# Statistics and small columns of the first stage by four column tiles, early projections in a bank of their own, own tokens as one tile of 64

## The edit

The column sums of squares, the 12 small columns and the key norms are each computed with a stationary side of 32 columns, once for each quarter of the 512 tokens, into four column tiles of one bank (`by_quarter`), and then transposed once. The small columns read the raw input and weights times gain, in the place between the input's blocks. 1 / rms is computed as rows, in token quarters. The early narrow projections (Q, FQ, C, B) use a bank `gb[2]` of their own and no longer take a turn in the two others. Wherever the own 64 tokens are stationary they are one column tile of 64 in place of two of 32. The warm-up has 3 products in place of 7. GpSimd no longer splits the narrow weights; it makes the tiles `sel`.

```diff
+EARLY_NARROW = [x for x in EARLY + FILL[0] if x[0] not in WITH_UNITS]
...
-        (diag, rms_row, pr0, pr1, pt, q_tok, qc, yc, ytap, yth, ysg) = overlay(
-            [("diag", [P, NT, P]), ("rms_row", [P, T])],
+        (rn, rms_row, sel, pr0, pr1, pt, q_tok, qc, yc, ytap, yth, ysg) = overlay(
+            [("rn", [P, NT, P]), ("rms_row", [P, T]), ("sel", [P, NT, P])],
...
-        def bank_of(a):
-
-            return gb[a] if a < 2 else acc[a % 2]
+        def bank_of(x):
+
+            if x in EARLY_NARROW:
+                return gb[2]
+            return gb[A[x]] if A[x] < 2 else acc[A[x] % 2]
+
+        def copied(eng, g):
+
+            if (g, 0) in EARLY_NARROW:
+                eng.wait_ge(sig["nev_ok"], EARLY_NARROW.index((g, 0)) + 1)
+            else:
+                read_out(eng, A[g, 0])
+
+        def quarters(b):
+            return b.rearrange("p (t c) -> p t c", c=ROOM)
...
+            sp.dma_start(ws[:, :, :], w_small.rearrange("p (k c) -> p k c", c=ROOM)).then_inc(sig["ws_in"], 16)
...
-            sp.dma_start(ws[:, :, :], w_small.rearrange("p (k c) -> p k c", c=NARROW)).then_inc(sig["ws_in"], 16)
...
-                for j in range(4):
-                    t = own + j % 2 * HALF
-                    pe.matmul(o[HALF * j:HALF * (j + 1), 0:QRT], x[:, t:t + HALF], w[:, j // 2 * QRT:(j // 2 + 1) * QRT],
+                for j in range(2):
+                    pe.matmul(o[OWN * j:OWN * (j + 1), 0:QRT], x[:, own:own + OWN], w[:, j * QRT:(j + 1) * QRT],
                               start=start, stop=False)
                 for j in range(4):
                     mm = pe.matmul(o[HALF * j:HALF * (j + 1), QRT:TILED], x[:, halo:halo + HALF], w[:, j * P:(j + 1) * P],
...
-                a = A[x]
                 for k in range(KT):
                     gap(k)
-                    if k == 0:
-                        bank_free(a)
+                    if k == 0 and x not in EARLY_NARROW:
+                        bank_free(A[x])
+                    if k == 0 and x in EARLY_NARROW and x != EARLY_NARROW[0]:
+                        pe.wait_ge(sig["nev_ok"], EARLY_NARROW.index(x))
...
+            def by_quarter(o, stationary, moving, start, stop):
+
+                for j in range(NT):
+                    mm = pe.matmul(o[HALF * j:HALF * (j + 1), 0:P], stationary, moving[:, j * P:(j + 1) * P], start=start, stop=stop)
+                return mm
+
+            def narrow_columns(k):
+
+                if k == 0:
+                    pe.wait_ge(sig["wsg_ok"], 1)
+                if k % 2 == 0:
+                    pe.wait_ge(xin[k // 2], 16)
...
+                mm = by_quarter(fb[2], ws[:, k, :], x_in[:, k, :], k == 0, k == KT - 1)
+                if k == KT - 1:
+                    mm.then_inc(sig["first_mm"], 1)
+
             def norm_sums():
 
                 pe.wait_ge(sig["cst_in"], 16)
-                pe.wait_ge(sig["xsum_ok"], 2)
+                pe.wait_ge(sig["xsq_dve"], 2)
+                for k in range(KT):
+                    if k == 4:
+                        pe.wait_ge(sig["xsq_act"], 2)
+                    mm = by_quarter(fb[0], ones[:, 0:HALF], x_sq[:, k, :], k == 0, k == KT - 1)
+                mm.then_inc(sig["first_mm"], 1)
+
+            def norm_row():
+
+                pe.wait_ge(sig["rn_ok"], 1)
+                pe.wait_ge(sig["warm_ok"], 2 + NT)
                 for j in range(NT):
-                    for a in range(4):
-                        mm = pe.matmul(fb[0][:, j:j + 1], x_sq[:, a, P * j:P * j + P], ones[:, 0:1], start=a == 0, stop=a == 3)
-                mm.then_inc(sig["rstat_mm"], 1)
-
-            def norm_row():
-
-                pe.wait_ge(sig["diag_ok"], 1)
+                    pe.matmul(fb[1][:, j * P:(j + 1) * P], sel[:, j, :], rn[:, 0, :], start=True, stop=True)
+                pe.transpose(fb[0][:, P:2 * P], rn[:, 0, :], ident).then_inc(sig["first_mm"], 1)
+
+            def narrow_scales():
+
+                pe.wait_ge(sig["col_ok"], 1)
                 for n, c in enumerate((C_NOWN, C_NHALO)):
-                    pe.matmul(fb[0][:, 4 + n:5 + n], cst[:, c, :], rcol, start=True, stop=True)
-                pe.matmul(fb[1][:, :], ones, diag[:, :, :], start=True, stop=True).then_inc(sig["rown_mm"], 1)
+                    mm = pe.matmul(fb[0][:, 2 * P + n:2 * P + n + 1], cst[:, c, :], rcol, start=True, stop=True)
+                mm.then_inc(sig["first_mm"], 1)
...
-                for t in range(NT):
-                    c = H * t + h
-                    mm = pe.matmul(fb[0][:, c:c + 1], sq[:, h, P * t:P * (t + 1)], ones[:, 0:1], start=True, stop=True)
-                mm.then_inc(sig["stat_mm"], 1)
-
-            def narrow_columns():
-
-                pe.wait_ge(sig["ws2_ok"], 2)
-                for k in range(KT):
-                    pe.matmul(fb[2][0:2 * NARROW, :], ws2[:, k, :], xg_h[:, k, :], start=k == 0, stop=False)
-                    mm = pe.matmul(fb[2][0:2 * NARROW, :], ws2[:, k, :], xg_l[:, k, :], start=False, stop=k == KT - 1)
-                mm.then_inc(sig["nar_mm"], 1)
+                by_quarter(fb[0], cst[:, C_HEAD, HALF * h:HALF * (h + 1)], sq[:, h, :], h == 0, h == H - 1).then_inc(sig["stat_mm"], 1)
+
+            def square_turn():
+
+                pe.wait_ge(sig["ss_ok"], 1)
+                pe.transpose(fb[0][:, P:2 * P], rn[:, 1, :], ident).then_inc(sig["stat_mm"], 1)
 
             def narrow_turn():
 
                 pe.wait_ge(sig["nar_ok"], 1)
-                for t in range(NT):
-                    mm = pe.matmul(fb[2][:, NARROW * t:NARROW * (t + 1)], nar[0:2 * NARROW, t * P:(t + 1) * P],
-                                   cst[0:2 * NARROW, C_FOLD, FOLD_NARROW], start=True, stop=True)
-                mm.then_inc(sig["small_mm"], 1)
+                pe.transpose(fb[2][:, P:2 * P], nar[:, 0:P], ident).then_inc(sig["first_mm"], 1)
...
                 def gap(k):
-                    if x == (G_K, 1) and k == 6:
+                    if x == (G_K, 0) and k % 2 == 0:
+                        narrow_columns(k)
+                        narrow_columns(k + 1)
+                    if x == (G_K, 1) and k == 0:
                         norm_sums()
+                    if x == (G_K, 1) and k == 5:
+                        norm_row()
                     if x == (G_Q, 0) and k == 0:
                         pe.wait_ge(sig["xw_ok"], 1)
-                    if x == (G_Q, 0) and k == 6:
-                        norm_row()
-                    if x == (G_K, 2) and k == 0:
-                        narrow_columns()
-                    if x == (G_FQ, 0) and k == 4:
+                    if x == (G_Q, 0) and k == 2:
+                        narrow_scales()
+                    if x == (G_Q, 0) and k == 5:
                         narrow_turn()
-                    if x == (G_V, 2) and k == 4:
+                    if x == (G_V, 2) and k == 2:
                         reverse_columns()
                     for u in range(H):
-                        if x == ((G_K, 3), (G_V, 0), (G_V, 1), (G_V, 2))[u] and k == (4 if u == 3 else 0):
+                        if x == ((G_K, 3), (G_V, 0), (G_V, 1), (G_C, 0))[u] and k == 4:
                             square_sums(u)
+                    if x == (G_V, 2) and k == 4:
+                        square_turn()
...
-            for k in (0, 2, 4, 6):
+            for k in (4, 6):
                 act.activation(x_sq[:, k:k + 2, :], x_in[:, k:k + 2, :], ACT.Square).then_inc(sig["xsq_act"], 1)
-                if k == 2:
-                    for hf in range(2):
-                        hi(1, hf)
+            for hf in range(2):
+                hi(1, hf)
+            act.wait_ge(sig["first_mm"], 1)
+            act.copy(nar[:, 0:P], fb[2][:, 0:P]).then_inc(sig["nar_ok"], 1)
...
+                if u == 2:
+                    evict(G_Q, q_tok)
+                if u == 3:
+                    evict(G_FQ, fq_tok)
...
+            dve.wait_ge(sig["ws_in"], 16)
+            dve.tensor_tensor(ws[:, :, :], ws[:, :, :], prm[:, PRM["g1"]].unsqueeze(2).broadcast_to([P, KT, ROOM]), ALU.mult)\
+               .then_inc(sig["wsg_ok"], 1)
             for k in range(KT):
                 dve.wait_ge(sig["xgh_ok"], k + 1)
                 dve.scalar_tensor_tensor(out=xg_l[:, k, :], in0=x_in[:, k, :], scalar=prm_col("g1", k),
                                          in1=xg_h[:, k, :].bitcast(F32), op0=ALU.mult, op1=ALU.subtract).then_inc(sig["xgl_ok"], 1)
                 if k in (1, 3):
                     (lo_first if k == 1 else lo_second)(0)
+            for k in (0, 2):
+                dve.tensor_tensor(x_sq[:, k:k + 2, :], x_in[:, k:k + 2, :], x_in[:, k:k + 2, :], ALU.mult).then_inc(sig["xsq_dve"], 1)
+            lo(1)
+            dve.wait_ge(sig["first_mm"], 2)
+            link(dve.tensor_scalar(rn[:, 1, :], fb[0][:, 0:P], 1.0 / D, EPS, ALU.mult, ALU.add))
+            rsqrt(rn[:, 0, :], rn[:, 1, :], rn[:, 2, :], sig["rn_ok"])
```

(129 more changed lines are left out.)

## The program it belongs to

```python
def hybrid_mixer(xn, w_in, ...):                  # xn = rmsnorm(x, norm1_g)
    proj = xn @ w_in
    qkv_a, z_a, beta_logit, a_logit, bch, qkv_c, f_logit, gate_logits = split_cols(proj)
    qkv_a = jax.nn.silu(causal_dwconv(qkv_a, conv_qkv))
    qa, ka, va = jnp.split(qkv_a, 3, axis=-1)
    qa, ka, va = l2norm(qa.reshape(hd)), l2norm(ka.reshape(hd)), va.reshape(hd)
    beta = jax.nn.sigmoid(beta_logit)
    g = -jnp.exp(a_log) * jax.nn.softplus(a_logit + dt_bias)
    oa = gated_delta_rule(qa, ka, va, g, beta)
    ...                                           # short convolution, forgetting attention, gates, w_o

def conv_glu_ffn(xn, w_up, conv_ffn, w_down):
    h = causal_dwconv(xn @ w_up, conv_ffn)
    gate, up = jnp.split(h, 2, axis=-1)
    return (jax.nn.silu(gate) * up) @ w_down
```

## Baseline

| what | value |
|---|---|
| median of 3 runs | 416.48 us |
| the profiled execution: its time, its span on the slowest core | 416.79 us, 415.0 us |
| spans of the eight cores | 408.4 to 415.0 us |
| TensorE (PE), VectorE (DVE), ScalarE (ACT) busy | 388.8, 188.4, 98.9 us |
| 40 to 60 us: PE, DVE, ACT busy, DMA share | 20.00, 12.51, 7.66 us, 0.97 |
| 60 to 100 us: the same | 34.75, 27.77, 13.12 us, 0.31 |
| 300 to 415 us: PE busy, DMA share | 104.62 us, 0.76 |

### One profiled run, no edit

One profiled execution on the slowest core, in us unless ns is written; L12 is line 12 of the kernel. 1 busy time (PEld: TensorE's weight loads), 2 busy tenths in 40 slices (PEclk: granted clock), 3 DMA queues, 4 the chain that ended last, 5 costly groups with the idle time before them and its releaser, 6 DMA issues.

```text
span 415.0 us, 9579 instructions; the slowest of 8 cores (408.4 to 415.0 us)
## 1 busy us (share of the span) xinstructions
PE 388.8 (94%) x4210; PEld 263.6 (64%) x4210; DVE 188.4 (45%) x467; ACT 98.9 (24%) x231; POOL 52.7 (13%) x65
## 2 busy tenths in 40 slices
PE   8699998978999999898999999999979999999992
PEld 3485687757688877785667776677756444445430
DVE  1833826956864495634452292413511134334402
ACT  3821514313142224311223211422000011111100
POOL 0010000131155021400244023100000000000000
PEclk9988998998999999999999999999989999999997
DMA  7999983080432020207545399645997999999501
GB/s 201 320 337 335 333 265 103 0 305 0 161 145 101 2 101 2 101 2 253 179 179 182 126 312 331 193 183 182 297 339 271 306 336 348 336 343 338 223 0 25
DMA packets 13401, 84.01 MB, mean 202 GB/s; under 512 B 1584, under 2 KB 1968, under 8 KB 3888
## 3 DMA queue, kind: packets, MB, share of 16 engines
q1 hardware_dynamic: 13360, 83.40, 59.4%
HBM read 83.13 MB, written 0.26 MB: 201 GB/s over the span
## 4 chain that ended last, share of the span: by engine, by line
PE 85%; DVE 7%; DMA 3%; issue 2%; ACT 2%; SPq 0%; DVEq 0%; ACTq 0%
PE acc L495 14%; PE acc L995 10%; PE acc L498 6%; PE acc L466 6%; PE acc L467 6%; PE acc L468 6%; PE fb L1016 5%; PE gb L999 5%; PE gb L682 3%; DMA x_in<-xT_in 3%; PE gb L699 3%; PE gb L697 3%; PE fb L960 1%; PE fb L538 1%; PE fb L735 1%
## 5 line engine op out<-in xcount | busy, mean ns | idle before, releaser
L495 PE MATMUL acc<-ring,xw 128*32 128x256 f32 x704 | 55.7, 388 | 0.0
L466 PE MATMUL acc<-xg_h,w_h 128*128 128x512 f32 x112 | 48.9, 436 | 5.3 <-ACT c_tok L1059 3.9
L467 PE MATMUL acc<-xg_l,w_h 128*128 128x512 f32 x112 | 45.1, 403 | 0.0
L468 PE MATMUL acc<-xg_h,w_l 128*128 128x512 f32 x112 | 44.9, 401 | 0.0
L1339 POOL TENSOR_TENSOR olev<-lt,msk 128x256 f32<-128x256 f32 x24 | 21.8, 914 | 123.8 <-DVE lt L1553 73.6
L1032 ACT CAST w_h<-ring 128x512 fp32r<-128x512 f32 x32 | 19.6, 617 | 70.1 <-PE acc L468 61.8
L498 PE MATMUL acc<-ring,xw 128*32 128x128 f32 x704 | 35.5, 274 | 0.0
L498 PEld LDWEIGHTS acc<-ring,xw 128*32 128x32 f32 x704 | 22.9, 111 | 15.6 <-issue 0.6
L995 PE MATMUL acc<-ring,r 128*32 128x512 f32 x208 | 29.3, 595 | 0.0
L1600 DVE TENSOR_TENSOR xi<-xi,gb 128x256 f32<-128x256 f32 x20 | 8.4, 420 | 45.1 <-PE gb L699 45.1
L466 PEld LDWEIGHTS acc<-xg_h,w_h 128*128 128x128 f32 x112 | 21.8, 194 | 9.5 <-ACT c_tok L1059 4.3
(11 more groups left out here) (391 smaller groups left out, 718.0 us busy)
## 6 DMA issues: line engine op xcount, KB each, us to landing
ring<-wstream_in SPq DMA_DIRECT2D x55, 1024.0 KB, 8.3
ring_k<-wstream_in SPq DMA_DIRECT2D x6, 1024.0 KB, 9.7
ring_wh<-wstream_in SPq DMA_DIRECT2D x5, 1024.0 KB, 8.8
ring_wl<-wstream_in SPq DMA_DIRECT2D x4, 1024.0 KB, 9.9
ring_rows<-wstream_in SPq DMA_DIRECT2D x4, 1024.0 KB, 9.6
x_in<-xT_in SPq DMA_DIRECT2D x4, 512.0 KB, 10.5
ring<-wstream_in SPq DMA_DIRECT2D x2, 512.0 KB, 10.1
msk<-masks_in SPq DMA_DIRECT2D x1, 832.0 KB, 13.7
```

Source lines behind the costliest of these rows:

```text
L466: pe.matmul(o, wh, xh, start=start, stop=False)
L467: pe.matmul(o, wh, xl, start=False, stop=False)
L468: return pe.matmul(o, wl, xh, start=False, stop=stop)
L495: pe.matmul(o[HALF * j:HALF * (j + 1), 0:QRT], x[:, t:t + HALF], w[:, j // 2 * QRT:(j // 2 + 1) * QRT], start=start, stop=False)
```

## Expected

TensorE was taken to set the time in the first 105 us, mostly waiting for turns of two PSUM banks. 416.5 - 14.5 (early savings) - 2 (clock) + 3.4 (costs and returned waits) gave about 403.5 us, range 395 to 411.

## On the chip

Change in run time: +5.7%.

The changed kernel takes 440.15 us (median of 4 runs, 439.86 to 441.62) against 416.81 us (median of four again, one of them at 429.63; 416.48 without it): ratio 1.0571, 95% interval 1.0538 to 1.0603. It is about 24 us slower, where 13 us less was forecast. In some executions some of the cores run at a lower granted clock, whatever the kernel; comparisons here leave these out, so a median over all runs of a kernel can lie above the time that its ratio stands for.

The account below looks back on a forecast made before the run.

Parts of the forecast that it names:

- the tile of 64 should be neutral: Own tokens' products: one tile of 64 costs nothing extra, as the down projection runs 64 instructions in 14.0 us.
- the way to the other side: Alternating tiles of 64 and 32 drain TensorE at some 230 steps, 0.1 us each: 23 us, about 426 us; slower 0.09.
- Sums of squares: Early stage, column sums on TensorE: 4.61 us should become about 1.8 us, counted as 3 us gained.
- Key norms: Early stage, TensorE: 4.0 us should become about 1.2 us with the turn, 2.8 us gained.
- Small columns: Early stage: the 12 small columns move to where TensorE waits for the input, so all 3.79 us go.
- Waits for the banks: Early stage: a bank of their own removes waits for read-outs of C and FQ, 3.9 and 1.4 us, counted as 5.
- Clock: Clock was 0.73 during column sums, 0.80 in the next 10.5 us; denser streaming may bring back about 2 us.
- Later stages should simply move forward: After the early stage: stages start earlier by the gain, since the weight stream waits for free buffers there.

## Afterwards

### Why the prediction was wrong

**The step that failed: the tile of 64 should be neutral.** It was read from the down projection, where two tiles of 64 follow two tiles of 64 and run at the streaming rate. They do, before and after (14.0 us for 64 instructions). But there the width never changes. In the other projections each block of the input is one step, the own tokens' products and then the earlier tokens'. There the own tokens' tiles of 64 alternate with the earlier tokens' tiles of 32, and each change of width costs TensorE about 0.145 us: in the up projection a step grew from 0.86 + 0.43 to 1.01 + 0.57 us. This is the main cause of the measured outcome, 440 us and not 403.5. With the own tokens put back to tiles of 32 and all else of the change kept, the kernel took about 405.5 us, 11 us less than before. The tile of 64 alone on the old kernel took about 456 us, 40 us more. With the tile kept, but the width changed twice in four steps and not eight times, it took about 409 us.

**The mechanism.** While the width stays, the weight loads of the next group run under the products of this one: they started 0.6 us ahead of its end. At a change of width they started only with the end of the last products. The trace of the kernel before had shown this: right behind a product 128 wide, the own tokens' products of the up projection took 0.99 us and not 0.86. The prediction named this as the way to the other side, with 0.1 us for each of some 230 steps, 23 us, and an end at about 426 us. The number of steps was too high (184) and the cost of a step too low (up to two changes, 0.29 us), so that the tile cost 35 us beside the rest of the change and the kernel ended at 440. It stood at a chance of 0.09, and should have weighed more, since a row of that trace held the price.

**Why 35 to 40 us and not 184 x 0.29 = 53.** This sum, the expectation of the experiments, missed as well: it counted too many changes. In the records of the traces, TensorE's products change the width 124 times in the kernel before and 432 times with the tile of 64 alone. That is 308 more and not 368, since 60 of the 184 steps stand right behind a product 128 wide, where the old kernel changed the width already. 40 us for 308 changes are 0.13 us each. In the up projection alone, between the old kernel and the changed one, 25 changes became 109 and 67.3 us became 79.4: 84 more for 12.1 us, 0.14 each. The reordered kernel has 206 changes where the changed one has 448, and took 31 us less, again 0.13 each. Beside the rest of the change the tile adds 308 changes too (140 to 448), but only 35 us, 0.11 each. There a part was hidden in waits: without the tile of 64 the stretches from the branches to the end of the up projection hold 5.7 us in which TensorE is not busy, with it none.

**The early stage: the sum was near, its terms less so.** The forecast was 13 us net. With the tiles of 32 put back, the chunk products began at 93.2 us and not at 107.4, 14.2 us earlier. All of that is shorter busy time of TensorE (96.8 to 82.5 us up to there); its idle time up to there was 10.6 us before and 10.7 after.
- Sums of squares (1.8 us forecast): 1.88 us, near. Key norms (1.2 forecast with their turn): 1.7 us and 0.3 for the turn, so they gave 2.0 us and not 2.8.
- Small columns (all 3.8 us to go): they take 3.0 us of TensorE in their new place, between the first unit's products. The column sums, which stand behind that unit, began at 22.2 us in the changed kernel; in the old one the second unit itself began at 20.5 us. So part of the gain was given back. The granted clock of the first 20 us goes with it: 0.83 for 1.00 before, and 0.50 from 12 to 16 us, half of full speed, the lower of the two levels (1.2 GHz), with products of 512 columns at 0.43 us and not 0.23 until 17.4 us. That the shorter warm-up caused this was not tried.
- Waits for the banks (5 us to go): those of 3.9 and 1.4 us are gone, but the idle time as a whole did not fall. In the first 20 us it rose from 4.8 to 7.1 us, from there to the chunk products it fell from 5.8 to 3.6, 2.2 us less. A wait for the read-out of Q (1.4 us) is new. The one for the low part of the weights was there before, 2.8 us in two pieces; it is 3.3 us in one in the changed kernel and 3.7 with the tiles of 32 put back.
- Clock (2 us to come back): 0.91 from 20 to 60 us and 0.93 from there to the chunk products became 1.00 in both. At most 0.09 x 40 + 0.07 x 47.4 = 6.9 us; this term was too small, and it made up for the others. So that the net came out near the forecast is in part luck.

The wait for the low part of the weights before, and those that the changed kernel had in place of the bank waits (PE, 0 to 110 us; total, times, longest):

```profile
PE gb L466 <- DVE w_l L1383: 2.8, 2, 1.8
```

```profile
PE gb L481 <- DVE w_l L1418: 3.3, 1, 3.3
PE gb L509 <- ACT q_tok L1095: 1.4, 1, 1.4
```

**Later stages should simply move forward.** Not wholly, on the slowest core. With the tiles of 32 put back, 14.2 us of gain at the chunk products were 10.6 at the end. The branches gave 2.6 us more (21.3 to 18.7), but the output projection took 14.6 us for 12.9 and the up projection 71.7 for 67.3. In these two TensorE was not busy for 4.4 us, against 0.7 before, and in the up projection it was also busy 2.2 us longer, at a granted clock of 0.98 for 1.00. The DMA share there is 0.91 and 0.97, so a late weight stream is the likely reason for the waits; that is argued, not shown. The median core lost less: its span went from 412.3 to 399.4 us, 12.9 us less.

### What to carry to other kernels

Column tiles are cheap as long as their width stays the same from one product to the next: count the changes of width on TensorE's queue, not the instructions or the steps, and price each from a row where the width already changes. Where two widths are needed, order the products so that many of one width follow each other. Fewer, larger instructions gained nothing here, where the products ran at the streaming rate already: four steps of own tokens took 4 x 0.86 us as tiles of 64 behind one another, and 0.86 us each as tiles of 32.

### What the runs showed of the hardware that was not expected

- A change of column-tile width costs 0.13 to 0.15 us, between 64 and 32 in either direction as from 128 to 32, and once for each change, whether 4 or 32 instructions follow.
- The granted clock of the early stage was 0.91 and 0.93 before, and 1.00 after, with and without the tile of 64 (20 to 60 us, and from there to the chunk products). With the tile of 64 alone on the old kernel it stayed at 0.92 and 0.90 (20 to 60 us, and 60 to 112), so another part of the change did it; which one was not separated.
